# Order of VectorE's and ScalarE's work where up quads meet down quads

**Profile.** One profiled execution on the slowest core, in us unless ns is written; L12 is line 12 of the kernel. 1 busy time (PEld: TensorE's weight loads), 2 busy tenths in 40 slices (PEclk: granted clock), 3 DMA queues, 4 the chain that ended last, 5 costly groups with the idle time before them and its releaser, 6 DMA issues.

```text
span 3287.2 us, 62707 instructions; the slowest of 8 cores (3272.4 to 3287.2 us)
## 1 busy us (share of the span) xinstructions
PE 3169.0 (96%) x22468; PEld 2057.5 (63%) x22468; DVE 2041.3 (62%) x3045; ACT 1145.4 (35%) x2458; POOL 842.7 (26%) x882
## 2 busy tenths in 40 slices
PE   6999999999999999999899999999899999999998
PEld 4656666666666655666566666665456666666667
DVE  4354336978776645533597887555962259787765
ACT  2333224534434233322353443422331145344342
POOL 0220000254453021000035445302400002534540
PEclk8999999999999999999999999999999999999999
DMA  6566885676667876677867676898467666777783
GB/s 151 105 147 128 163 166 106 118 127 120 125 122 143 186 168 148 134 172 161 148 121 128 117 128 119 149 195 191 110 123 146 113 116 115 120 120 124 123 147 96
DMA packets 83696, 446.92 MB, mean 136 GB/s; under 512 B 11168, under 2 KB 19552, under 8 KB 39648
## 3 DMA queue, kind: packets, MB, share of 16 engines
q0 software_dynamic: 48672, 349.58, 61.0%
q1 hardware_dynamic: 29136, 87.87, 8.8%
q10 hardware_dynamic: 5584, 5.45, 0.6%
HBM read 769.82 MB, written 28.24 MB: 243 GB/s over the span
## 4 chain that ended last, share of the span: by engine, by line
PE 77%; DVE 12%; DMA 6%; issue 3%; ACT 1%; DVEq 0%; SPq 0%; ACTq 0%; POOLq 0%
PE ps L163 77%; DMA xrX<-x 2%; DVE a2p L163 2%; DVE wD L163 2%; DVE wE L163 2%; DMA wsl<-wst 1%; DMA xs<-xp 1%; DVE wS L163 1%; DVE a2e L163 1%; DVE ct L163 1%; DVE ctEX L163 1%; DVE ctS L163 1%; DVE rden L163 1%; DMA ush<-ud 1%; DMA ud<-um 0%
## 5 line engine op out<-in xcount | busy, mean ns | idle before, releaser
L163 PE MATMUL ps<-nT,wsl 128*128 128x352 bf16 (+3 forms) x5632 | 872.9, 314 | 22.8 <-DVE nT L163 12.0
L163 PEld LDWEIGHTS ps<-nT,wsl 128*128 128x128 bf16 x5632 | 549.4, 99 | 341.3 <-issue 57.6
L163 POOL DMA_DIRECT2D wsl<-wst x326 | 182.2, 559 | 1430.0 <-PE ps L163 1233.7
L163 ACT ACTIVATE ps<-ps 128x352 f32<-128x352 f32 x504 | 225.7, 448 | 544.3 <-PE ps L163 339.2
L163 PE MATMUL ps<-a2p,wsl 128*128 128x352 bf16 (+2 forms) x2464 | 375.8, 305 | 12.7 <-DVE a2p L163 8.6
L163 PEld LDWEIGHTS ps<-a2p,wsl 128*128 128x128 bf16 x2464 | 235.8, 98 | 129.4 <-issue 16.9
L163 DVE TENSOR_TENSOR wS<-wsl 128x2048 bf16<-128x2048 bf16 x168 | 263.7, 1569 | 15.1 <-DMA wsl<-wst 15.1
L163 PE MATMUL ps<-hbe,wD 128*128 128x352 bf16 x1536 | 260.5, 312 | 5.4 <-DVE wD L163 5.4
L163 PE MATMUL ps<-hbp,wsl 128*128 128x352 bf16 x1536 | 260.6, 313 | 2.2 <-DVE hbp L163 1.3
L163 PE MATMUL ps<-hbp,wS 128*128 128x352 bf16 x1536 | 260.5, 312 | 0.0
L163 PE MATMUL ps<-mixT,wsl 128*128 128x352 bf16 x1536 | 232.0, 314 | 6.2 <-DMA wsl<-wst 5.3
(11 more groups left out here) (190 smaller groups left out, 4422.6 us busy)
## 6 DMA issues: line engine op xcount, KB each, us to landing
wsl<-wst POOLq DMA_DIRECT2D x326, 1024.0 KB, 9.7
H<-x SPq DMA_DIRECT2D x48, 352.0 KB, 8.5
xrP<-x SPq DMA_DIRECT2D x32, 352.0 KB, 5.1
xrX<-x SPq DMA_DIRECT2D x32, 352.0 KB, 21.1
y<-H SPq DMA_DIRECT2D x8, 1408.0 KB, 15.3
xs<-xp SPq DMA_DIRECT2D x8, 512.0 KB, 8.8
wx<-wst POOLq DMA_DIRECT2D x3, 1024.0 KB, 21.5
ud<-um ACTq DMA_DIRECT2D x64, 46.0 KB, 3.2
```

The lines of the kernel that those rows point to most:

```text
L163: i = getattr(eng, ins[0])(**ins[1])
```

**Old kernel.**

| | before |
|---|---|
| time, median of 3 | 3293.51 us |
| profiled execution, its time and span | 3288.72 us, 3287.2 us |
| PE busy | 3169.0 us (96%) |
| DVE, ACT, POOL busy | 62%, 35%, 26% |
| granted TensorE clock, mean of the core | 0.990 |
| PE's waits for VectorE's `wD` | 5.4 us in 9 waits, longest 0.6 |
| PE's waits for VectorE's `a2p` | 8.6 us in 9 waits, longest 1.0 |
| PE's waits for ScalarE's copy to `m3` (`m`) | 14.0 us in 12 waits, longest 1.7 |
| PE's waits for ScalarE's copies to PSUM (`ps`) | 4.8 us in 19 waits, longest 0.6 |

**Task.**

```python
def _finish(x, y_att, y_conv, gates, w_attn_o, w_out, norm2_g, w_up, w_down):
    ya = y_att @ w_attn_o
    mix = (gates[..., 0, :] * ya + gates[..., 1, :] * y_conv) @ w_out
    h = x + mix
    z = _rmsnorm(h, norm2_g) @ w_up
    return h + jnp.square(jax.nn.relu(z)) @ w_down
```

**Modification.** Three things are reordered, and no arithmetic changes. In the edge quad, the combination of the pair before last no longer runs before `wD` of the next quad, but is put off into the turn quad, where it runs with the last pair's: sums `b` and differences `B` of both pairs first, then `c`, `C` and `a` of both. In the turn quad, ScalarE's square of M5 comes after the two copies of the down quad's M3 instead of before them.

```diff
@@ -1177,7 +1177,8 @@
                     act(x, X[:, n], AF.Copy)
                     if up:
                         stt(c[:, :], X[:, n], 0.0, LM[:, hi], ALU.max, ALU.mult, after=[x])
-                        square(q, name, c)
+                        if not end:
+                            square(q, name, c)
                     else:
                         tt(H[:, j, hi], X[:, n], H[:, j, hi], ALU.add, after=[x])
                     return
@@ -1247,19 +1248,25 @@
                             f()
                         due = []
                     product(q, "M5")
-                    take(q, "M5")
+                    take(q, "M5", turn)
+                    c5 = res["M5"]
                     product(q, "M7")
                     take(q, "M7")
                     if turn:
                         weights(g, q + 1, "E")
                         early(q + 1, "M3")
+                        square(q, "M5", c5)
                         weights(g, q + 1, "S")
                     loads.pop(0)()
                     if not turn:
                         early(q + 1, "M4")
-                    for f in due:
-                        f()
-                    if not turn:
+                    if edge:
+                        weights(g, q + 1, "D")
+                    else:
+                        for f in due:
+                            f()
+                        due = []
+                    if not turn and not edge:
                         weights(g, q + 1, "D")
                 if last and fb == 3 and up and j == 1:
                     last_slab(0)
@@ -1276,13 +1283,15 @@
                     weights(g, q + 1, "D")
                 product(q, "M6")
                 take(q, "M6", edge)
-                late, due = [], []
+                late = []
                 if up:
                     r = dict(res)
                     late = [lambda q=q, n=n, r=r, e=edge: square(q, n, r[n], n == "M6" and not e)
                             for n in (("M6", "M2") if edge else ("M2", "M6"))]
-                    if fb < 3:
+                    if fb < 3 and not edge:
                         due = [lambda fb=fb, j=j: combine(fb, j)]
+                    elif fb < 3:
+                        due = [lambda fb=fb, j=i, w=w: combine(fb, j, w) for w in ("bB", "cCa") for i in (6, 7)]
                 early(q + 1, "M1")
                 if not edge:
                     weights(g, q + 2, "E")
```

**Predicted.** TensorE (96% busy) was taken as the bound; M1 moves ahead 0.35 + 0.66 - 0.17 = 0.84 us, up to 1.0, at nine places, 7.6 to 9 us: 3293.5 - 8.5 = 3285.0 us, 3275 to 3289 in eight cases of ten.

**After the run.** Run time stayed within half a per cent, down by 0.47%.

The kernel after takes 3278.28 us (median of five runs, 3276.9 to 3279.14), the kernel before 3293.43 us beside it. The ratio is 0.9953, with a 95% interval of 0.9942 to 0.9964: 15.1 us less, where 8.5 us had been forecast. As a gain, that interval is 12 to 19 us. The forecast of 3285 us had a range of 3275 to 3289 us, and the time lies in it.

The account below looks back on a forecast made before the run.

Parts of the forecast that it names:

- waits of 2.95 us a turn: TensorE's idle time for wD, the last difference and ScalarE's copies; the change removes all three, 26.6 us in all.
- each were worth its length: Case that the chain before M1 does not bind: nearly the whole 26.6 us back, 3267 us, one chance in ten.
- M1 holds the gain back: Behind M4, M1 waits for the copy after M4, whose order the change leaves; M1 moves ahead only 0.84 to 1.0 us.
- new idle time before M1: At each of nine places TensorE idles about 1.9 us before M1 instead of at the removed waits.
- M1's slack: Copy after M4 ended 646.03, M1 began 646.52; less 0.14 us from copy to matmul, 0.35 us of slack.
- The term for VectorE: VectorE reaches the takes sooner by 0.66 us idled for ScalarE's squares, less perhaps 0.17 us for wD beside GpSimd's multiplication.

**Why the prediction was right in direction and mechanism, and where its sizes were off.**

What sets the gain is a chain that ends at TensorE's product M1 at each of the nine places where up quads meet down quads, and not the length of the waits that the change removes: M1 came 1.0 us sooner at each on average, 9.1 us in all, with the order of semaphore waits held fixed. (M1 to M7 are the seven products of a quad; the turn quad is the up quad that stands in front of a block's first down quad, the edge quad the one before it; a take is VectorE's reading of a product out of PSUM; the last difference is the last subtraction that the down quad's M3 needs.) The change aimed at waits of 2.95 us a turn (0.60 for `wD`, 0.95 for the last difference, 1.40 for ScalarE's copies). If each were worth its length, 26.6 us would have come back. With the semaphore waits of each instruction sorted by name in both kernels, the three MLP stages shrank by 8.3 us in the median of the cores and 9.1 us on core 0. The prediction had said 0.84 to 1.0 us for each place, 7.6 to 9 us in all, and a time of 3285 us (3275 to 3289). The measured 3278.3 us lies in the range, but it is 15.1 us less than before; what goes beyond 9.1 us is not the mechanism that was predicted, and is told below.

**That M1 holds the gain back was right.** M1 of the down quad waits for the copy after M4; ScalarE makes that copy behind the square of M7, which hangs on GpSimd's product and on VectorE's take of M7, behind all the additions. About 1.9 us of new idle time before M1 had been forecast (by its own sum, 2.95 - 0.84, it would be 2.1), and 1.78 us came at the first turn. Not all the other waits went, as the prediction had said: M7 of the turn quad still waits 0.39 us, for a copy of ScalarE instead of 0.60 us for `wD`. It did not matter, since M1 waits behind it. The test was to put M4's copy ahead of M7's square: M1 then waited for nothing, and the MLP stages took 1395.2 us instead of 1408.5. The order of TensorE's products was the same in both. So 13.3 us of what the change had set free had been held by that one place in ScalarE's order.

**Moving the square was worth M1's slack, as argued.** The prediction put the slack at 0.35 us a turn. The square alone, with sorted waits, gained 0.25 us a turn and 2.2 us in all, though it removed the 1.40 us wait before M4. In the sorted kernels it is 0.24 us from the end of the copy to M1 (11.22 to 11.46 us after the edge quad's M1) where the prediction had read 0.14 us from the trace of before, and that takes the 0.1 us off.

**The term for VectorE was mis-sized.** The prediction added the whole 0.66 us of VectorE's idle time before the last difference and took off 0.17 us because `wD` would run beside GpSimd's multiplication: 0.49 us net; no line showed the 0.17 us. Measured with sorted waits it was 0.88 us at the second turn of the first group. The idle time did not go; it fell from 0.72 to 0.41 us, a gain of 0.31 us. GpSimd's product of M7, held up by `wD`, takes 1.78 us instead of 0.93, so ScalarE comes later to the squares that the last difference needs. And the meeting with GpSimd was a gain for VectorE and no loss: `wD` kept its 1.21 to 1.22 us, and the difference that had taken 0.91 us takes 0.34 us now, 0.57 us less. The trace of before already showed the difference starting 0.21 us behind GpSimd's product and taking 0.91 us instead of 0.34.

At the very turn that the prediction was read from, the first one on core 4, its number came out almost right, and by luck: VectorE reached the take of M5 0.52 us sooner (0.49 forecast) and M1 came 0.90 us sooner (0.84 forecast), but VectorE's idle time before the last difference did not shrink at all there, it grew from 0.66 to 0.78 us. The gain came from the difference that is no longer slowed (0.57 us) and from one gap of 0.07 us that went with the order of the waits.

The Trainium skill, in "SBUF — State Buffer", the section "SBUF: two separate sides", says that a VectorE instruction with two SBUF inputs and a GpSimd instruction that reads SBUF share a port pair as an exclusive lock, and that whichever starts first has it for its whole instruction. The traces agree: `wD` started 0.22 to 0.23 us ahead of GpSimd's product and was not slowed, the product took 0.85 us longer; with the additions kept behind `wD`, the next addition started during the product and took 1.07 us instead of 0.33; the take of M2, which has an input in PSUM, took 0.52 us in the same place.

**So the place of the additions matters as well as that of wD.** With `wD` first and the additions still in the edge quad, the step from M1 to M1 at the turn shrank by 0.18 us, no more than with the square moved alone, VectorE still idled 0.67 us before the last difference, and the time was that of before (ratio 1.0000). Only with the additions put off does the take of M2 stand beside GpSimd's product, and only then do the first additions fill VectorE's wait for the squares.

**What the prediction had not in it at all is the order of semaphore waits.** Time fell by 15.1 us and the MLP stages by 11.6 us. Of these, 8.3 to 9.1 us are the reordering. The other 2.5 to 3.3 us lie with the builds. Each build of this program issues the waits of its instructions in an order of its own: of VectorE's 168 takes of M6, 160 had the slow order (the wait for VectorE itself, which is met last, ahead of the one for TensorE) in the build before and 84 in the build after. The kernel before, with nothing changed but that order, took 1420.4 us (slow order throughout) or 1410.7 us (fast order) in its MLP stages. In builds with orders of their own the square alone seemed to be worth 9.4 us, and with the order fixed it is worth 2.2. The kernel after was not run with the fast order, so how much the reordering adds to it is not known; the fast order alone brings the kernel before within 2.2 us of the kernel after by the stages.

**About 3.5 us stay open.** They are the difference between 15.1 us and 11.6 us and lie outside the MLP stages, in stages whose program did not change. In the two profiled executions these stages were not shorter after but 2 to 3 us longer. The kernel before took 3291.7 and 3289.8 us (medians) in later comparisons, so 2 to 4 us of the first difference may be a matter of the chip and the hour; that was not tested. The 11.6 us of the stages lie just below the 12 to 19 us of the first comparison's interval. The sorted pair, 0.9975 against 0.9999, differs by 0.24%, 8 us, which fits the stages.

Three of the nine turns gained about 0.9 to 1.0 us and six 1.20 to 1.26 us in the kernel after. In the former the last difference started later than in most others, by 0.37 us at the first and 0.28 us at the other two. At the first the profile puts it behind ScalarE's next copy, but the records of the waits show both of its waits over by 640.82 us and its start at 641.23 on core 4. Why is not settled.

**What to carry to other kernels.**

When a change removes waits of the engine that bounds the kernel, follow the order of every other engine to the next thing that the engine needs; the gain is the slack at that point plus what moves the chain to it, and here that was a third of the 26.6 us of waits. Compare stages and steps within them rather than whole times, and look at stretches that the change does not touch: when they differ, something else differs between the builds. A program that takes the order of its waits from a hash set should fix that order before small changes are judged. Sorting by name makes two builds comparable but need not be fast: here it was the slow order, and the fast one had the wait that is met last at the end.

**What the runs showed of the hardware.**

The order in which an instruction's semaphore waits are issued costs time on VectorE. Where a wait that is met long before is issued behind the one that is met last, the next instruction starts 0.07 us later (0.69 against 0.62 us between the takes of M2 and M6, 1.23 against 1.16 us from `wS` to the take of M5). In stretches where VectorE sets the pace this made 8.75 against 8.35 to 8.63 us a quad, and 9.7 us in the three MLP stages together. The traces' records of the waits show the cost by itself: behind the wait that is met last, a second one stands 0.07 us later (1685.13 and 1685.20 us) and the instruction another 0.07 us later (1685.26), where without it the instruction follows the last wait at once, in 0.07 us (1688.71 and 1688.78). The Trainium skill, in "Perfetto Trace Analysis", the section "Identifying Dependency Chains", says that an instruction that waits for several engines may have extra semaphore instructions inserted in front of it. The traces agree: the take of M6 has two of them, 1685.13 and 1685.20 us.

GpSimd's product over 352 columns took 0.93 us when VectorE's difference of two SBUF tiles started behind it, and the difference took 0.91 us instead of 0.34. The same product took 1.78 us when the 1.22 us `wD` had started 0.22 us before it.
